# A mixture-of-experts layer on one core: expert results gated and added into the residual by the store

## What was changed

The scatter of expert results goes to the rows of h in HBM and adds there (`compute_op=ALU.add`), so the buffer of 4,096 rows and the combining stage are gone. The slot table has three entries for each slot: token, row of h, gate; unused slots name spare rows behind h, which are filled with finite values. ScalarE and VectorE multiply a pass's results by the gates as they take them from PSUM. The second bias is no longer added in the passes: behind the last pass TensorE multiplies the gates (32 experts x 128 tokens, turned in the router's stage) with the 32 bias rows, and VectorE adds the product to h before the last norm, which now stands in the expert stage. In passes of one block, the fifth of the six pieces of the next pass that are prepared ahead is rounded behind the taking of the results instead of ahead of it. The second block's start in the table is planned by itself.

```diff
+SLOTS = -(-(TAIL + NE * REGION) // P) * P
+
+SLOTS_P = SLOTS // P
+SPARE = SLOTS_P + TAIL
...
+            sp.wait_ge(s["h2"], 4)
+            for f in range(0, SPARE, P):
+                n = min(P, SPARE - f)
+                sp.dma_start(scratch["h"][SEQ + f:SEQ + f + n, :], h[0:n, 0, :]).then_inc(s["h_spare"], 16)
...
+            for n in range(2):
+                for c in range(4):
+                    pe.wait_ge(s["all_gates"], 4 * n + c + 1)
+                    m = pe.transpose(ps[2 + n][0:NE, P * c:P * c + P], all_gates[:, 4 * n + c, :], ident[:, :])
+                m.then_inc(s["gates_ps"], 1)
...
+            def gates_spread(t):
+
+                dve.wait_ge(s["gates"], t + 1)
+                dve.tensor_tensor(weighted[:, :, :], hot[:, t % 2, :, :], over_heads(gates_of(t), TOPK, NE), ALU.mult).then_inc(s["weighted"], 1)
+                dve.wait_ge(s["weighted"], t + 1)
+                dve.tensor_reduce(all_gates[:, t, :], weighted[:, :, :].rearrange("p j e -> p e j"), AX_X, ALU.add).then_inc(s["all_gates"], 1)
...
+            sp.wait_ge(s["used"], NPIECE * n)
+            sp.dma_start(b2[:, :], a["b2"][0]).then_inc(s["b2"], 16)
+            sp.dma_start(g_fin[:, :], a["g_final"].partition_broadcast(P)).then_inc(s["g_fin"], 16)
+            sp.wait_ge(s["stored"], 32 * n)
+            for t in range(NT):
+                sp.dma_start(ht[t][:, :], scratch["h"][P * t:P * t + P, :]).then_inc(s[f"h{t}"], 16)
+            for t in range(NT):
+                sp.wait_ge(s["result"], t + 1)
+                sp.dma_start(out[0, P * t:P * t + P, :], ht[t][:, :]).then_inc(s["written"], 16)
+            sp.wait_ge(s["written"], 16 * NT)
...
                 pool.wait_ge(s["out_idx"], 32 * n)
-                pool.wait_ge(s["y_left"], 2 * n)
+                pool.wait_ge(s["y_left"], 4 * n)
                 pool.wait_ge(s["met"], 2 * n)
                 met()
                 for b in range(2):
-                    pool.indirect_dma_start(scratch["y"], bass.IndirectOffsetOnAxis(ap=out_idx[0:ROWS[b], b, 1:2], axis=0),
+                    pool.indirect_dma_start(scratch["h"], bass.IndirectOffsetOnAxis(ap=out_idx[0:ROWS[b], b, 1:2], axis=0),
                                             y[0:ROWS[b], b, :], None,
-                                            bounds_check=SEQ * TOPK - 1, oob_is_err=False).then_inc(s["stored"], 16)
+                                            compute_op=ALU.add).then_inc(s["stored"], 16)
...
-                        if c == FCH - 1:
-                            if (n, b) == (0, 0):
-                                pe.wait_ge(s["bias2"], 16 * i + 16)
-                            m = pe.matmul(ps_y[b][n][:, :], ones3[:, b, :], bias3[:, FF2 + 512 * n:FF2 + 512 * n + 512], start=False, stop=True)
-                            if (n, b) == (1, nb - 1):
-                                m.then_inc(s["out"], 1)
...
+            pe.wait_ge(s["y_left"], 4 * n)
+            pe.wait_ge(s["b2"], 16)
+            for t in range(NT):
+                if t >= 3:
+                    pe.wait_ge(s["biased"], 2 * (t - 3) + 2)
+                for c in range(2):
+                    pe.matmul(ps_b[t % 3][c][:, :], ahead.gates_t[:, t, :], b2[:, 512 * c:512 * c + 512], start=True, stop=True).then_inc(s["b2_ps"], 1)
...
-                rounded(i, 16)
-                act.wait_ge(s["out"], i + 1)
+                if nb == 2:
+                    rounded(i, 16)
+                act.wait_ge(s["used"], NPIECE * i + NPIECE)
                 if not is_first(i):
                     act.wait_ge(s["stored"], 32 * i)
-                m = act.activation(y[:, 0, 0:512], ps_y[0][0][:, :], ACT.Copy)
+                act.wait_ge(s["out_idx"], 32 * i + 32)
+                m = act.activation(y[:, 0, 0:512], ps_y[0][0][:, :], ACT.Copy, scale=gate(0))
                 if nb == 2:
                     for n in range(2):
                         m = act.activation(y[0:TAIL, 1, 512 * n:512 * n + 512], ps_y[1][n][TAIL:P, :], ACT.Copy)
                 m.then_inc(s["y_left"], 1)
-                bias2_in(i + 1)
+                if nb == 1:
+                    rounded(i, 16)
                 rounded(i, 17)
...
+            for t in range(NT):
+                act.wait_ge(s["biased"], 2 * t + 2)
+                if t:
+                    act.wait_ge(s["ss"], t)
+                act.activation(junk[:, :], ht[t][:, :], ACT.Square, scale=1 / 32, accum_out=stat[:, 2 * t:2 * t + 1]).then_inc(s["ss"], 1)
...
-                rest_of(i, 16)
-                dve.wait_ge(s["out"], i + 1)
+                if nb == 2:
+                    rest_of(i, 16)
+                dve.wait_ge(s["used"], NPIECE * i + NPIECE)
                 if not is_first(i):
                     dve.wait_ge(s["stored"], 32 * i)
-                m = dve.tensor_copy(y[:, 0, 512:D], ps_y[0][1][:, :])
+                dve.wait_ge(s["out_idx"], 32 * i + 32)
+                m = dve.tensor_scalar(y[:, 0, 512:D], ps_y[0][1][:, :], gate(0), None, ALU.mult)
                 if nb == 2:
-                    dve.wait_ge(s["y_left"], 2 * i + 1)
+                    dve.wait_ge(s["y_left"], 4 * i + 1)
                     for n in range(2):
                         cols = slice(512 * n, 512 * n + 512)
-                        m = dve.tensor_tensor(y[0:TAIL, 1, cols], ps_y[1][n][0:TAIL, :], y[0:TAIL, 1, cols], ALU.add)
-                m.then_inc(s["y_left"], 1)
+                        dve.tensor_tensor(y[0:TAIL, 1, cols], ps_y[1][n][0:TAIL, :], y[0:TAIL, 1, cols], ALU.add).then_inc(s["y_left"], 1)
+                    dve.wait_ge(s["y_left"], 4 * i + 3)
+                    m = dve.tensor_scalar(y[0:TAIL, 1, :], y[0:TAIL, 1, :], gate(1), None, ALU.mult)
+
+                m.then_inc(s["y_left"], 1 if nb == 2 else 3)
+                if nb == 1:
+                    rest_of(i, 16)
                 rest_of(i, 17)
...
-def combine_stage(nc, a, gates, scratch, out):
...
-            def load(t):
-                sp.dma_start(got[t % AHEAD][:, :, :], scratch["y"][TOPK * P * t:TOPK * P * (t + 1), :].rearrange(
-                    "(p j) d -> p j d", j=TOPK)).then_inc(s[f"got{t % AHEAD}"], 16)
-                sp.dma_start(hb[t % AHEAD][:, :], scratch["h"][P * t:P * t + P, :]).then_inc(s[f"h{t % AHEAD}"], 16)
-
...
+            def biased(t):
+                dve.wait_ge(s[f"h{t}"], 16)
+                for c in range(2):
+                    cols = slice(512 * c, 512 * c + 512)
+                    dve.wait_ge(s["b2_ps"], 2 * t + c + 1)
+                    dve.tensor_tensor(ht[t][:, cols], ps_b[t % 3][c][:, :], ht[t][:, cols], ALU.add).then_inc(s["biased"], 1)
+
+            def normalised(t):
                 dve.wait_ge(s["rstd"], t + 1)
+                dve.scalar_tensor_tensor(ht[t][:, :], ht[t][:, :], stat[:, 2 * t + 1:2 * t + 2], g_fin[:, :],
                                          ALU.mult, ALU.mult).then_inc(s["result"], 1)
 
+            biased(0)
+            dve.wait_ge(s["g_fin"], 16)
+            for t in range(1, NT):
+                biased(t)
+                normalised(t - 1)
+            normalised(NT - 1)
```

More of the change, by code:

```diff
@@ L135, in __init__ @@
         self.got = ctx.enter_context(nc.sbuf_tensor("gathered", [P, 2, D], F32))
-        self.idx = ctx.enter_context(nc.sbuf_tensor("row_index", [P, 2, 2], I32))
-        ctx.enter_context(nc.sbuf_tensor("ahead_end", [P, 8188 // 4 - 4], F32))
+        self.idx = ctx.enter_context(nc.sbuf_tensor("row_index", [P, 2, 3], I32))
+        self.gates_t = ctx.enter_context(nc.sbuf_tensor("gates_turned", [NE, NT, P], F32))
+        ctx.enter_context(nc.sbuf_tensor("ahead_end", [P, 8188 // 4 - 6 - NT * P], F32))
 def is_first(i):
@@ L1058, in cross_stage @@
         iota_e = sb("iota_e", [P, NE])
-        entry = sb("slot_entries", [P, NT, TOPK, 2], I32)
+        entry = sb("slot_entries", [P, NT, TOPK, 3], I32)
         slots = sb("slots", [P, NT, TOPK], I32)
-        zero_slots = sb("zero_slots", [P, NE * REGION // P, 2], I32)
-        bias_all = sb("bias_all", [P, (FF2 + D) // 4])
-        bias_parts = sb("bias_parts", [P, 3, (FF2 + D) // 4], BF16)
+        zero_slots = sb("zero_slots", [P, SLOTS_P, 3], I32)
+        bias_all = sb("bias_all", [P, FF2 // 4])
+        bias_parts = sb("bias_parts", [P, 3, FF2 // 4], BF16)
         stat = sb("stat2", [P, 4 * NT + 12])
@@ L1078, in cross_stage @@
         picked = sb("picked", [P, TOPK, NE])
+        weighted = sb("weighted", [P, TOPK, NE])
+        all_gates = sb("all_gates", [P, NT, NE])
         mask = sb("mask", [P, NE])
@@ L1114, in pair, with gates_of @@
             return ps[2 * (t % 2):2 * (t % 2) + 2]
+        def gates_of(t):
+            return entry[:, t, :, 2].bitcast(F32)
         @block.sync
@@ L1154, in _ @@
             sp.wait_ge(s["h_out"], 16 * NT)
+            sp.wait_ge(s["h_spare"], 16 * -(-SPARE // P))
             sp.wait_ge(s["parts_out"], 16)
@@ L1175, in _ @@
             pool.memset(zero_slots[:, :, 0:1], SEQ).then_inc(s["setup"], 1)
```

(72 more changed lines are left out.)

113 lines of the change are left out of this document (13 added, 100 removed).

## The program it belongs to

```python
def moe(u, w_router, b_router, w1, b1, w2, b2):
    logits = xt @ w_router + b_router
    top_vals, top_idx = lax.top_k(logits, TOP_K)
    gates = jax.nn.softmax(top_vals.astype(jnp.float32), axis=-1).astype(xt.dtype)
...
    def expert_block(args):
        toks, e = args
        hdn = xt[toks] @ w1[e] + b1[e]
        return clamped_swiglu(hdn) @ w2[e] + b2[e]
...
    y_rows = y_rows.reshape(n_rows, d) * row_gate[:, None]
    out = jnp.zeros((n_tok, d), xt.dtype).at[row_tok].add(y_rows)

h = h + moe(rmsnorm(h, g_ffn), ...)
return rmsnorm(h, g_final)
```

## The kernel as it stood

| | before |
|---|---|
| median of 3 runs | 2459.52 us (2458.33 to 2461.56) |
| profiled execution, time | 2465.73 us |
| profiled execution, span | 2464.1 us |
| PE busy | 2206.2 us (90%) |
| DVE busy | 1762.5 us (72%) |
| ACT busy | 1253.8 us (51%) |
| POOL busy | 547.8 us (22%) |
| HBM read, written | 519.78 MB, 41.80 MB |
| queue of GpSimd's indirect DMAs | 35.51 MB, 3.9% of 16 engines |

### One profiled run, no edit

One profiled execution on the slowest core, in us unless ns is written; L12 is line 12 of the kernel. 1 busy time (PEld: TensorE's weight loads), 2 busy tenths in 40 slices (PEclk: granted clock), 3 DMA queues, 4 the chain that ended last, 5 costly groups with the idle time before them and its releaser, 6 DMA issues. The chain is left out here.

```text
span 2464.1 us, 32224 instructions
## 1 busy us (share of the span) xinstructions
PE 2206.2 (90%) x9915; PEld 1712.9 (70%) x10029; DVE 1762.5 (72%) x2067; ACT 1253.8 (51%) x1592; POOL 547.8 (22%) x527
## 2 busy tenths in 40 slices
PE   5899997988986699999999999999999999999950
PEld 3666675866775577777777777777777777777730
DVE  3156735643465578798899797899988787977768
ACT  3133334213331456576677565676666556655543
POOL 1000002311024213123232141224322131211125
PEclk9999998997997799999999999999999999999975
DMA  4410004004321678798799697899988687966658
GB/s 116 77 35 18 26 22 137 1 5 148 128 105 52 224 274 320 253 362 308 287 357 363 222 370 260 324 370 357 358 300 291 228 310 262 343 219 224 227 218 321
DMA packets 257947, 543.19 MB, mean 220 GB/s; under 512 B 38860, under 2 KB 59060, under 8 KB 256866
## 3 DMA queue, kind: packets, MB, share of 16 engines
q1 hardware_dynamic: 229192, 506.17, 57.7%
q0 software_dynamic: 21040, 35.51, 3.9%
q10 hardware_dynamic: 7658, 0.75, 0.2%
HBM read 519.78 MB, written 41.80 MB: 228 GB/s over the span
## 5 line engine op out<-in xcount | busy, mean ns | idle before, releaser
L2105 DVE TENSOR_TENSOR w_rest<-raw_piece,w_rounded 128x2048 fp32r<-128x2048 f32 x414 | 929.4, 2286 | 106.6 <-ACT w_rounded L2022 106.4
L2022 ACT ACTIVATE w_rounded<-raw_piece 128x2048 fp32r<-128x2048 f32 x414 | 771.8, 1917 | 67.1 <-issue 37.8
L1889 PE MATMUL ex_h<-w_rounded,uT 128*128 128x512 f32 x1088 | 442.1, 406 | 3.3 <-issue 3.3
L1891 PE MATMUL ex_h<-w_rounded,uT 128*128 128x512 f32 x1088 | 429.8, 395 | 0.0
L1890 PE MATMUL ex_h<-w_rest,uT 128*128 128x512 f32 x1088 | 429.7, 395 | 0.0
L1839 POOL TENSOR_TENSOR spare<-spare 128x1 f32<-128x1 f32 x69 | 104.9, 1521 | 966.0 <-DVE y_rows L2185 527.8
L1889 PE MATMUL ex_y<-w_rounded,actT 128*128 128x512 f32 x544 | 232.7, 428 | 11.6 <-DVE actT L2143 11.6
L1889 PEld LDWEIGHTS ex_h<-w_rounded,uT 128*128 128x128 f32 x1088 | 206.1, 189 | 47.3 <-issue 3.6
L1891 PEld LDWEIGHTS ex_h<-w_rounded,uT 128*128 128x128 f32 x1088 | 205.5, 189 | 45.2
L1890 PEld LDWEIGHTS ex_h<-w_rest,uT 128*128 128x128 f32 x1088 | 205.4, 189 | 44.6
L1890 PE MATMUL ex_y<-w_rest,actT 128*128 128x512 f32 x544 | 214.9, 395 | 0.0
(11 more groups left out here) (348 smaller groups left out, 3649.2 us busy)
## 6 DMA issues: line engine op xcount, KB each, us to landing
raw_piece<-in_w SPq DMA_DIRECT2D x414, 1024.0 KB, 6.4
expert_rows<-expert_y_dram SPq DMA_DIRECT2D x8, 2048.0 KB, 10.4
w_in_raw<-in_w_in SPq DMA_DIRECT2D x14, 512.0 KB, 3.6
h_dram<-h_rows SPq DMA_DIRECT2D x8, 512.0 KB, 2.6
moe_rows_dram<-moe_rows SPq DMA_DIRECT2D x8, 512.0 KB, 2.7
h_tile<-h_dram SPq DMA_DIRECT2D x8, 512.0 KB, 11.5
out_rows<-result SPq DMA_DIRECT2D x8, 512.0 KB, 9.2
x_rows<-in_x SPq DMA_DIRECT2D x3, 1024.0 KB, 8.4
```

The lines of the kernel that those rows point to most:

```text
L1889: pe.matmul(ps, lhsT[0], rhs[0], start=start, stop=False)
L1891: return pe.matmul(ps, lhsT[1], rhs[0], start=False, stop=False)
L2022: act.activation(w_hi[place_ % AHEAD][:, :], raw[place_][:, :], ACT.Copy).then_inc(s["hi"], 1)
L2105: dve.tensor_tensor(w_lo[q][:, :], raw[q][:, :], w_hi[q % AHEAD][:, :].bitcast(F32), ALU.subtract).then_inc(s["lo"], 1)
```

## Timing with the edit

New time over old: 0.9766, so faster.

| | before | after |
|---|---|---|
| median | 2459.59 us (2458.33 to 2461.56, 4 runs) | 2402.56 us (2400.77 to 2405.47, 4 runs) |
| profiled execution, span | 2464.1 us | 2399.1 us |
| ratio | | 0.9766, 95% interval 0.9752 to 0.9779 |

The change takes 57.0 us off, 2.3%. The two profiled executions differ by more, 65.0 us of span: the one of before took 2465.73 us, 6 us above its median, and the one of after 2400.77, the lowest of its four.

The account below looks back on a forecast made before the run. TensorE was taken to bound the kernel between about 860 and 2350 us. From 2459.5 us, minus 21 (bias matmuls), minus 41 (end), plus 1 (router), plus 3 (stores) gave 2401 us, range 2387 to 2424.

Parts of the forecast that it names:

- the bias matmuls: Ending every pass's output banks: dropping 90 matmuls at 0.23 us each takes 21 us off TensorE.
- the end of the kernel: From the last expert store's issue to the span's end: 42 us instead of 83, so 41 us less.
- allowances: Time added to the forecast: 1 us for the router's part, 3 us for the stores that read and rewrite h.
- the new tile's loop: After the last store, per h tile: two bias additions, square, power and scaling, about 3.8 us; 8 tiles make 30 us.
- the bytes: Reads at the kernel's end: 4 MB of h after the change instead of 20 MB.
- Accumulating in memory: Expert stores now read and rewrite h, and padded rows are written too: 3 us allowed.
- The rival: Accumulating stores make weight loads the limit in all 23 one-block passes, each 3.4 us longer: 2475 us; slower 0.05.
- The router's additions: Router's part: one pair of short VectorE operations per tile, up to 1 us before the last table entry.

## Afterwards

### Why the prediction was right, and where its terms were not

The time was forecast at 2401 us with a range of 2387 to 2424; it is 2402.56. That it came so close is luck: the bias matmuls gave 8 us less than forecast, the end of the kernel gave 4 to 7.5 us more, and 4 us of allowances were hardly needed.

**The main cause of the gain is the end of the kernel.** The combining stage took 64.2 us for its eight tiles, and what replaces it takes 22.9; with the barrier and the first load the stretch behind the last store falls from 83.1 to 34.6 us, 48.5 of the 65.0 us between the two profiled spans. It was forecast at 41, from 83 to 42. The step that was mis-sized is the new tile's loop, 3.8 us assumed, 2.4 us measured where VectorE sets it (two additions of 0.69 and a scaling of 1.28, the square and GpSimd's power hidden behind the next tile's additions); the two tiles whose product TensorE delivers late end 2.9 and 3.4 us behind the tile before. The profiled execution of before has a long end: with only the second-bias matmuls left out of the kernel before, whose end is the same, the stretch from the last taking of results to the end of the span took 84.3 us, not the 87.9 of before (2376.19 to 2464.1). In the changed kernel it is 39.1 (2360.05 to 2399.1), so by that kernel the end gives 45 us.

**Why the old end was long.** The prediction named only the bytes: 20 MB to read, of which 4 MB stay. They are one of two limits. With 6 MB fewer to read the kernel before gained 3.6 us; with GpSimd's addition cut to one column 3.7; with both 14.2. A tile of the combining stage reads 2.5 MB and writes 0.5 MB, which at the 423 and 386 GB/s of two stretches of it is an estimated 7.4 to 8.1 us, and VectorE's four operations take 7.0 us as long as one at a time is stretched, from 1.28 to about 3.4 us, while GpSimd adds two rows from SBUF. With both limits lowered a tile took 5.0 us. The change takes both away and gives VectorE less to do in each tile, 2.4 us instead of 5.0; how the 48.5 us divide among these was not tried further. The Trainium skill, "SBUF — State Buffer", section "Who interferes with whom", says that a VectorE instruction with two SBUF inputs contends with a GpSimd instruction that reads SBUF. By that rule, the traces agree: the scaling has two such inputs and takes 3.4 us beside the addition, and 1.28 in every tile once that is cut.

**The bias matmuls were forecast at 21 us, and the passes gained 12.6.** A pass is one expert's work on up to 128 tokens (one block) or 64 more (two blocks); it ended with two bias matmuls, or with four. The price of one, 0.23 us, is the distance of two matmuls in the trace before, and in a step between one-block passes it nearly holds: two of them gave 0.40 us when they alone were left out of the kernel before and 0.49 us in the changed kernel. What failed is the step that took 90 times this price "off the bounding engine", with no new wait. The passes are compared over the 32 steps behind the first, which are steady to 0.1 us between kernels with the same passes; they hold 84 of the matmuls, 19.3 us. The changed kernel gained 7.9 us there.

Most of what is missing is the order of work on VectorE. The change also puts the rounding of one weight piece, the fifth of the six that are prepared ahead for the next pass, behind the taking of the results in one-block passes. VectorE then still has two pieces (2.29 us each) to do when the next pass starts; if that pass has a second block, its rows come after them, and TensorE waits 1.35 us in each of eight passes. With the old order put back in the changed kernel these waits were 0.37 us, the 32 steps took 7.9 us less, a pair of a two-block and a one-block pass took 98.55 us instead of 99.54 (99.50 in the kernel before), and the kernel took 2396.39 us, 6.2 less. The description of the change names this order, and the prediction gave it no term.

The remaining 3.6 us are lost by leaving the matmuls out, whatever else changes. With the 90 left out of the kernel before, the time fell by 19.7 us (12.8 to 25.1 by its interval), but the 32 steps by 15.7 us, as in the changed kernel with the old order; TensorE's waits for VectorE's rows and activations grew from 13.0 to 18.0 us. The multiplication by the gates (0.75 us on VectorE in each two-block pass) is in one of these two kernels and not in the other, so no cost of it shows in the passes.

**Accumulating in memory was allowed 3 us.** It cost the passes nothing that shows, and the time does not tell it apart from none. With a plain store in the changed kernel the pair took 99.53 us instead of 99.54 and the kernel 2399.99 us instead of 2402.56, with overlapping intervals; the last store landed in 4.1 us instead of 5.5. The rival was that the adding stores occupy the DMA engines several times as long, until the weight loads become the limit in one-block passes and each of them grows by 3.4 us, a figure that no row of the trace before gives. It falls: the share of the queue that carries the stores was 8.1% of 16 engines with adding and 5.4% without, and a step between one-block passes was 36.79 us with adding, against 37.28 in the kernel before.

**The router's additions were allowed 1 us.** So small a cost can't be seen here. GpSimd's first operation of the expert stage starts at 811.2 us before and at 808.7 in the changed kernel, but at 807.8 in the kernel with only the bias matmuls left out, whose earlier stages are those of before: executions differ by more than the 1 us. These 2.5 us, the unsteady first step of the passes and the 3.6 us of the end above can account for the 8 us by which the two profiled spans differ more than the medians.

### What to carry to other kernels

A stage whose tiles have two limits of the same height hides each from an experiment on the other: cut both before you say that neither matters. Where a change takes work from the bounding engine, look also at what it moves on the engines that feed it: a piece of 2.3 us moved behind another operation took back 7.9 of the 15.7 us that leaving out the matmuls gave in the same steps. Compare steps inside the trace where they are steadier than the whole time. An accumulating store to memory replaced a buffer and the stage that read it; here its transfers were off the path, and only the last one's landing was paid.

### What the runs showed of the hardware

- An indirect store of 128 or 64 rows of 4 KB that adds in HBM took 8.6 us from issue to landing (median), the same store without adding 6.3; GpSimd's issue of one took 1.69 us instead of 1.06 (medians). The packets of their queue, gathers included, took half as long again (8.1% against 5.4% of 16 engines for the same 44.63 MB).
- In the changed kernel's end TensorE is late for two of the last three tiles. Its timeline for the float32 products of gates and biases (four records for a tile):

```profile
2360.47 4.60 PE L2069 MATMUL ex_y<-b_sb,gates_turned 32*128 32x512 f32 x8 [2.29 <-DMA b_sb<-in_b]
2364.87 3.62 PE L2069 MATMUL ex_h<-b_sb,gates_turned 32*128 32x512 f32 x4
2373.75 7.19 PE L2069 MATMUL ex_y<-b_sb,gates_turned 32*128 32x512 f32 x8 [5.26 <-DVE h_tile L2283]
```

The first eight, 2.3 us behind the last pass, take 4.60 us, the next four 3.62 and eight later ones 7.19. Busy time, clock and DMA share of both stretches:

```profile
2360.00:2365.00 5.00, 4.53 (x9) 2.01 (x10) 4.15 (x3) 2.67 (x2) 3.52 (x3) 0.81 0.67 147
2373.00:2392.00 19.00, 17.43 (x20) 6.40 (x20) 16.71 (x23) 8.10 (x15) 5.98 (x14) 0.50 0.80 322
```

The granted clock is 0.50 of full speed in the later stretch, the lower level (1.2 GHz). It is 0.81 in the mean of the first, and the four records from 2364.87 on, 0.9 us each, already have the pace of the later ones: the clock had fallen during TensorE's first products, after 2.3 us without work, and before the 5.3 us in which it waits for a buffer that the first tile of h has to free. At 3.5 us a tile TensorE is slower than VectorE's 2.4, and two of the last additions wait for it, 0.44 and 0.93 us. Whether a higher clock or a fourth buffer would shorten the end was not tried.
